# A hybrid streaming encoder step: one wait left out in a projection, and the sample's cross-attention scores regrouped by pairs of heads

**Profile.** How to read it: one execution, slowest core, us unless ns; L and a number is a source line. 1 busy time by engine, 2 the same in 40 slices (tenths; PEclk the granted TensorE clock), 3 DMA queues, 4 the chain that set the end, 5 groups by cost and what they waited for, 6 DMA issues and landing times.

```text
span 3116.4 us, 47899 instructions
## 1 busy us (share of the span) xinstructions
PE 3012.7 (97%) x20530; PEld 2856.8 (92%) x20530; DVE 1915.5 (61%) x1496; ACT 413.2 (13%) x763; POOL 90.6 (3%) x64
## 2 busy tenths in 40 slices
PE   7999998799999999999999998999999999999998
PEld 6888897798989899999999996898999999999997
DVE  5666665866636755555555658744676555566565
ACT  2000003221220211000110003311031100011001
POOL 0000000101000000000000001000000000000000
PEclk9999999999999999999999999999999999999999
DMA  6666653335444455555555552443445555555552
GB/s 241 223 217 211 225 181 94 110 100 176 130 140 135 122 162 166 169 164 162 162 163 165 158 173 73 151 160 122 148 135 162 164 168 166 162 162 162 163 160 71
DMA packets 432696, 489.09 MB, mean 157 GB/s; under 512 B 16801, under 2 KB 388279, under 8 KB 431223
## 3 DMA queue, kind: packets, MB, share of 16 engines
q1 hardware_dynamic: 421344, 453.01, 46.5%
q0 software_dynamic: 4432, 18.15, 1.7%
q10 hardware_dynamic: 6836, 16.73, 1.5%
HBM read 476.47 MB, written 11.40 MB: 157 GB/s over the span
## 4 chain that ended last, share of the span: by engine, by line
PE 89%; DVE 8%; ACT 1%; issue 1%; DMA 1%; ACTq 0%; DVEq 0%
PE ps L234 24%; PE ps L236 24%; PE ps L235 24%; PE ps L392 4%; PE ps L394 4%; PE ps L393 4%; DVE WL L1383 3%; DVE X L1642 1%; PE ps L455 1%; DVE WH L1381 1%; PE ps L736 1%; PE ps L760 1%; DVE XL L1637 1%; PE ps L727 0%; DMA RAW<-in_xa_wk 0%
## 5 line engine op out<-in xcount | busy, mean ns | idle before, releaser
L234 PE MATMUL ps<-XH,WH 128*128 128x288 f32 x3760 | 1118.6, 297 | 39.9 <-issue 13.1
L236 PE MATMUL ps<-XH,WL 128*128 128x288 f32 x3760 | 1112.9, 296 | 0.0
L235 PE MATMUL ps<-XL,WH 128*128 128x288 f32 x3760 | 1112.8, 296 | 0.0
L1381 DVE CAST WH<-RAW 128x2048 fp32r<-128x2048 f32 x433 | 537.9, 1242 | 849.3 <-PE ps L236 719.2
L1383 DVE TENSOR_TENSOR WL<-RAW,WH 128x2048 fp32r<-128x2048 f32 x433 | 1018.4, 2352 | 14.9
L234 PEld LDWEIGHTS ps<-XH,WH 128*128 128x128 f32 x3760 | 709.2, 189 | 50.1 <-issue 29.7
L235 PEld LDWEIGHTS ps<-XL,WH 128*128 128x128 f32 x3760 | 709.8, 189 | 0.5
L236 PEld LDWEIGHTS ps<-XH,WL 128*128 128x128 f32 x3760 | 709.5, 189 | 0.0
L234 PE MATMUL ps<-HH,WH 128*128 128x288 f32 x2048 | 604.7, 295 | 1.7 <-DVE WL L1383 1.7
L236 PE MATMUL ps<-HH,WL 128*128 128x288 f32 x2048 | 604.3, 295 | 0.0
L235 PE MATMUL ps<-HL,WH 128*128 128x288 f32 x2048 | 603.9, 295 | 0.0
(11 more groups left out here) (255 smaller groups left out, 1488.6 us busy)
## 6 DMA issues: line engine op xcount, KB each, us to landing
RAW<-in_mlp_up SPq DMA_DIRECT2D x128, 1024.0 KB, 5.5
RAW<-in_mlp_down SPq DMA_DIRECT2D x128, 1024.0 KB, 5.3
RAW<-in_xa_wk SPq DMA_DIRECT2D x32, 1024.0 KB, 5.1
RAW<-in_xa_wv SPq DMA_DIRECT2D x32, 1024.0 KB, 5.1
RAW<-in_xa_wq SPq DMA_DIRECT2D x32, 1024.0 KB, 5.4
RAW<-in_xa_wo SPq DMA_DIRECT2D x32, 1024.0 KB, 5.3
RAW<-in_w_in SPq DMA_DIRECT2D x22, 1024.0 KB, 5.4
RAW<-in_w_out SPq DMA_DIRECT2D x16, 1024.0 KB, 5.4
```

The source lines that it names most:

```text
L234: nc.tensor.matmul(out, wh, xh, start=start, stop=False)
L235: nc.tensor.matmul(out, wh, xl, start=False, stop=False)
L236: return nc.tensor.matmul(out, wl, xh, start=False, stop=stop)
L1381: V.tensor_copy(WH[:, h, :], RAW[:, s, :]).then_inc(split_hi, 1)
```

**Old kernel.**

| what | before |
|---|---|
| median of three runs | 3118.47 us |
| profiled execution, time | 3118.16 us |
| its span in the profile | 3116.4 us |
| TensorE matmul busy | 3012.7 us (97%) |
| VectorE busy | 1915.5 us (61%) |
| ScalarE busy | 413.2 us (13%) |
| mean granted TensorE clock | 0.991 |
| granted clock from 490 to 496 us | 0.83 |
| granted clock from 522 to 528 us | 0.66 |
| granted clock from 528 to 536 us | 1.00 |

**Task.**

```python
z = x @ w_in                                  # u | gate | c_q (512) | c_kv (256) | k_pe (64)
u, gate, c_q, c_kv, k_pe = z[..., :o1], z[..., o1:o2], z[..., o2:o3], z[..., o3:o4], z[..., o4:]
...
r = jax.nn.sigmoid(einsum(u_c, ga_w) + ga_b)  # the recurrence's gates
ig = jax.nn.sigmoid(einsum(u_c, gx_w) + gx_b)
log_a = -LRU_C * r * jax.nn.softplus(-lam)    # the decay is exp(log_a)
...
s = jnp.einsum('bqhd,bkhd->bhqk', q, k) * (MEM_HEAD_DIM ** -0.5)   # cross-attention, 4 heads
p = jax.nn.softmax(s, axis=-1)
```

**Change tried.** The projection `cq` no longer waits for its own count of outputs; the wait for the gate projection's outputs, in the line above it, stays. In cross-attention the sample's scores of heads 0 and 1 are issued together ahead of the prompt's scores of head 1, alternating between the heads, and those of 2 and 3 ahead of the prompt's scores of head 3. ScalarE waits for the scores of two heads, not of one, before it overwrites the keys of head 0.

```diff
             for b in blocks:
                 if before:
                     pe.wait_ge(sem(f"{before[0]}{b}"), before[1])
-                pe.wait_ge(*reached(f"{name}_out{b}", i))
+                if name != "cq":
+                    pe.wait_ge(*reached(f"{name}_out{b}", i))
...
                 kt = KT[h % 2]
 
-                def sample():
+                if h % 2:
                     for k in range(4):
-                        last = nc.tensor.matmul(ps[32 * h:32 * h + 32, 6, 0:256], QX[:, 4 * h + k, TP:T],
-                                                kt[:, k, 256:512], start=k == 0, stop=k == 3)
-                    return last
-
-                sample_last = sample()
+                        for hh in (h - 1, h):
+                            last = nc.tensor.matmul(ps[32 * hh:32 * hh + 32, 6, 0:256], QX[:, 4 * hh + k, TP:T],
+                                                    KT[hh % 2][:, k, 256:512], start=k == 0, stop=k == 3)
                 if h == 3:
-                    sample_last.then_inc(sem(f"{x}_s"), 1)
+                    last.then_inc(sem(f"{x}_s"), 1)
...
                     if h >= 2 and k == 0:
-                        act.wait_ge(*reached(f"{x}_s", h - 1))
+                        act.wait_ge(*reached(f"{x}_s", 2))
```

**Effect.** New time over old: 0.9925, so faster.

| what | before | after |
|---|---|---|
| median | 3118.41 us (3116.73 to 3118.89, 4 runs) | 3095.05 us (3091.51 to 3097.62, 4 runs) |
| ratio after to before | | 0.9925, 95% interval 0.9908 to 0.9942 |
| span of the profiled execution | 3116.4 us | 3095.8 us |

The change makes the kernel 23.4 us faster by the medians. The page of the changed kernel: its span, TensorE's busy time, the granted clock in 40 slices, and the costliest group (busy and mean ns of one, then idle time before it and what ended most of it).

A forecast was written before the change was run, and what follows sets the result against it. TensorE, with matmuls busy for 97% of the span, was taken to set the time. From 3118.5 us, 17.3 us for the projection and 6.8 us for the sample's scores came off, giving 3094.4 us, 8 times in 10 between 3090 and 3100.5.

The forecast's parts named there:

- The pauses and the slow chunks behind them: Query-latent projection: two idle stretches and the slow first chunk after each come back, some 18 us, counted as 17.3 us.
- The step that guarded the sum: Next projection: VectorE has the second chunk ready about half a microsecond before TensorE asks, so 17.3 us count, not some 18.
- The overlap of the sample's scores: Sample's scores, two layers: matmuls of two alternating heads overlap, gaining four times 1.7, or 6.8 us; without overlap about 1 us.
- the time of a pair: Sample's scores: two alternated heads take perhaps 2.0 us with the weight loads, where one head takes about 1.85 us.
- The inference from the weighting of the sample's values: 16 records took 3.16 us, not 7.5 us one after another, so matmuls writing different groups of 32 partitions overlap.
- That nothing would be taken back: Whole kernel: what TensorE loses in the two places is lost at the end and should come back in full.
- That each of 64 alternations might cost a gap of 0.4 us: Sample's scores: strongest way to end slower, gaps between heads costing 26 us in all, giving 3127 us; chance of slower 0.01.

**Why the prediction was right.**

It said 3094.4 us, between 3090 and 3100.5 us, and 3095.05 us was measured. The main cause is the wait left out of the query-latent projection, in which TensorE stood idle for ScalarE's work on the recurrence's gates that the products don't need: where the change acts it gained 17.7 us (the copy of the projection's last output moved from 536.02 to 518.33 us), and alone it made the kernel 13.4 us faster.

**The pauses and the slow chunks behind them, put at 17.3 us: right.** Two pauses, 4.08 and 9.05 us, are gone. With the wait kept and the pauses filled with other matmuls, the chunks behind them fell from 8.2 and 9.2 us to 6.7 us each, and the projection ended 4.2 us earlier: so the pauses themselves cost 13.5 us and the clock behind them about 4 us, where 4.8 us had been put for the chunks. The step that guarded the sum, that VectorE would have the second chunk of the next projection ready half a microsecond before TensorE asked, held: 524.15 against 524.8 us. Had it been late, the wait would only have moved; the 0.7 us taken off for it were not lost.

The clock part agrees with the Trainium skill, "TensorE: Matmul & The Clock Gate", Part 1, which says that the throttled state is the default and activity releases it: here the granted clock was 0.83 and 0.66 behind the pauses, a mix of 1.2 and 2.4 GHz, and 1.00 in the same work once the pauses were gone or filled.

**The overlap of the sample's scores, put at 6.8 us: the mechanism right, the size too small.** This part alone made the kernel 8.1 us faster. The term that was mis-sized is the time of a pair, put at 2.0 us, and so the 1.7 us gained by each of four pairs: a pair took 1.85 us from its first matmul to the prompt's, as long as one head alone (1.82 to 1.85 us), so that the first pair of a layer gained 1.8 us and the second 2.0 us. In the trace that is 7.7 us in all. The inference from the weighting of the sample's values, 16 records in 3.16 us where 7.5 us was reckoned one after another, carried over, though 3.16 us was not its price at full clock: the clock was granted at 0.60 there, and the same weighting in layer 1 took 1.95 us at 1.00.

The Trainium skill, "TensorEngine Tiling (Array Packing)", section Key Properties, states that different tiles can load weights and multiply in parallel. The trace agrees, with 16 records that write two groups of 32 partitions in 1.92 us, where 8 records for one group took 1.89 us.

**That nothing would be taken back: wrong, and it offset the rest.** The prediction said that what TensorE loses in the two places would come back in full. In the profiled execution the places gave 17.7 + 7.7 = 25.4 us, but the lead, that is how much earlier the same instructions start than before, shrank by 5.2 us between them, of which 0.2 us came back, and the span fell by 20.6 us. Of the 5.2 us, 3.1 us went in the first 23 us of the latent attention, where the same matmuls ran in part at granted clocks of 0.65 and 0.63 after the change and at 1.00 before; 1.2 us went ahead of it, most of that where the clock was 0.66 against 0.83 before, and 0.9 us later in it. With four matmuls added ahead of that stage the clock stayed at 1.00 there, the loss was 2.9 us, and the median was 3093.41 us against 3097.65 us of the changed kernel beside it. So the closeness of the forecast owes something to luck. Two errors had opposite signs, some 1.3 us too little for the two places together by the trace and no loss on the way. And the profiled execution, at 3097.62 us, was the slowest of four that reach down to 3091.51 us and differ in the mean granted clock; the median lies 2.6 us below it.

**That each of 64 alternations might cost a gap of 0.4 us, 3127 us: did not happen.** With the two heads one after the other, a pair took 2.74 us, 0.9 us more than in alternation: to alternate helps. The 64 count the records of the profile; four pairs of eight matmuls have 28 changes from one head to the other, and the same gap at each would have given some 3112 us.

**What to carry to other kernels.**

When one semaphore counts several kinds of events, waiting for "none yet" of one kind waits for all kinds counted ahead of it; look in the timeline for an engine that starts right after another's unrelated work. Price a pause of TensorE with the slow matmuls behind it: here 13.1 us of pauses cost 17.7 us. Matmuls with 32 result rows can be paired at little cost where they write different groups of 32 partitions and are issued alternately (here 16 records in 1.85 us, the time of 8); and a stage that is moved in time can lose clock in a later one, so compare the lead stage by stage.

**What the runs showed of the hardware that was not expected.**

The clock fell in the latent attention while TensorE was busy: from 615 to 619 us of the changed kernel's trace it was busy 4.00 of 4 us at a clock of 1.00, and from 623 to 627 us, still busy all the time, the clock was granted at 0.65. It was busy for only 2.16 and 3.06 of 4 us in the stretches from 603 to 611 us. That four matmuls added there keep the clock up rests on one trace and four timed runs; why the kernels that keep the wait need none of them was not found.

Runs of the changed kernel that differ by 6.1 us follow the mean granted clock: 3097.62 us at 0.990, 3096.26 at 0.991, 3093.83 at 0.992 and 3091.51 at 0.993.

Matmuls of two heads overlap in part even when all of one head's are issued ahead of the other's: 16 records in 2.74 us, against 1.85 us in alternation and 1.9 us for one head's 8. The second head's records began when four of the first head's eight were left, at 887.04 us, so they didn't begin in the order of issue.
